# Attention scores in pieces of 256, 128 and 256 keys for each row half, in one run of 1280 columns

## The chip, the cores and the metric

The kernel runs on one core of a Trainium2 chip. The metric is the device time of one execution in microseconds, the median of several runs. All times here are microseconds unless marked ns.

## What is computed

Two layers of a hybrid trunk run over 128 context tokens and 512 latent tokens. Each layer has three token mixers side by side (grouped-query attention, gated linear attention, differential attention), a gated merge, and a feed-forward part. The change touches only the two attentions of the latent tokens, which read 640 keys each: the 512 latent ones, and 128 of a cache.

```python
def gqa_block(q, k, v):
    s = jnp.einsum('bqkgd,bskd->bkgqs', q, k).astype(jnp.float32) * (HEAD_DIM ** -0.5)
    p = jax.nn.softmax(s, axis=-1).astype(v.dtype)
    return jnp.einsum('bkgqs,bskd->bqkgd', p, v)

def diff_block(q, k, v, lam):
    s = jnp.einsum('bqhmd,bshmd->bhmqs', q, k).astype(jnp.float32) * (HEAD_DIM ** -0.5)
    p = jax.nn.softmax(s, axis=-1)
    p = p[:, :, 0] - lam * p[:, :, 1]
    return jnp.einsum('bhqs,bshe->bqhe', p.astype(v.dtype), v)
```

The order of the keys is free, as long as scores, probabilities and values use the same one.

## The kernel before

A layer runs through stages: the gated linear attention, the projections of the two attentions, the attention itself (`attention`, L1179), the merge and the feed-forward tail. A barrier parts the stages, and the attention runs once in each of the two layers.

The attention goes through 36 steps a layer (L1183 to L1187). For each of four tiles of 128 queries there are four pairs of a `gqa` and a `diff` step, then one step for the context tokens (`ctx gqa` or `ctx diff`). A step works on two heads or two maps at once: one takes rows 0 to 63 of the array (`low`), the other rows 64 to 127 (`high`), since a head has 64 channels. So 32 steps a layer, 64 in all, have full scores of 2 x 640 columns.

Each engine runs its own list of instructions in order and waits on semaphores:

- TensorE (L1286 to L1383): `scores(s)` at L1288 multiplies the queries by the keys into three PSUM banks, b, b+1 and b+2, of 512 columns each. Two sets of three banks take turns, so the scores of step s wait until the exponentials of step s-2 are done (L1292). Then come transposes of the probabilities (L1370), 10 blocks of 128 in a gqa step and 5 in a diff step, in chunks of up to four blocks through banks 6 and 7, and the products with the values of the step before (`values`, L1319: L1329 for gqa, L1333 for diff).
- VectorE (L1455 to L1551): `maximum(s)` at L1459 reduces the 2 x 640 scores to two row maxima (L1462); `weigh(s)` at L1468 divides by the sums for gqa (L1476, L1479), and for diff subtracts the second map, weighted, from the first (L1484 to L1495). It also copies some chunks and outputs out of PSUM (L1545, L1520).
- ScalarE (L1394 to L1453): `exp` at L1396, one activation per half over 640 columns (L1402), and copies of chunks out of PSUM (L1418, L1422).
- GpSimd multiplies outputs by a norm weight (L1392). SyncE issues the next layer's modulation weights and the next stage's first loads (L1262 to L1284).

The scores of a step are four matmuls before. Tiles 0 to 3 are the latent keys, `TT` is the cache:

```python
matmul(ps[:, b + 1, 0:P],     low,  TT).then_inc("tail_scored", 1)   # L1299
matmul(ps[:, b + 2, :],       high, 0:4)                             # L1301
matmul(ps[:, b, :],           low,  0:4)                             # L1303
pe.wait_ge("tail_scored", ...)                                       # L1305
matmul(ps[:, b + 1, 384:512], high, TT)                              # L1306
```

So each row half has a piece of 512 and one of 128 columns. Both halves write into bank b+1 (columns 0 to 127 and 384 to 511), and the wait at L1305 keeps the second of these from starting before the first has ended. The low scores lie in columns 0 to 639 of the set in key order 0, 1, 2, 3, cache; the high ones in columns 896 to 1535 in key order cache, 0, 1, 2, 3. `both` (L1247) describes the two runs, 896 apart. `KEYS` (L1176) holds the two orders, and since they differ, the diff step needs two VectorE instructions, one of 512 columns (L1492) and one of 128 (L1494).

Of the kernel before, what the change touches and what calls it, by code (L numbers as in the profile page):

```python
# [25 lines left out]
ALU = mybir.AluOpType  # L26
# [3 lines left out]
P = 128  # L30
# [4 lines left out]
TT = (SEQ + DEC) // P  # L35
CTX = TT - 1
# [3 lines left out]
T = 2 * HALF  # L40
HD = 64
# [1131 lines left out]
                            turn += 1  # L1173


KEYS = [[0, 1, 2, 3, TT], [TT, 0, 1, 2, 3]]  # L1176


def attention(nc, m, d, L, nxt):  # L1179
# [3 lines left out]
    steps = []  # L1183
# [25 lines left out]
    for s, kind in enumerate(kind_of):  # L1209
        of_step.append([])  # L1210
        n, o = e_blocks[kind], s - 1 if s else None
# [29 lines left out]
    def bank(c):  # L1241
        return m.ps[:, 6 + c % 2, :]
# [4 lines left out]
    def both(s):  # L1247

        flat_set = score_set(s)
        return bass.AP(flat_set.tensor, flat_set.offset, [list(flat_set.ap[0]), [896, 2], [1, T]])  # L1250

    def quad(s):

# [7 lines left out]
    with m.block() as block:  # L1261
# [24 lines left out]
        @block.tensor  # L1286
        def _(pe):
            def scores(s):  # L1288
                kind, qt, j = steps[s]
                b = 3 * (s % 2)  # L1290
                if s >= 2:
                    pe.wait_ge(m.sem("exp_done"), 2 * (s - 2) + 2)  # L1292
                low, high = slice(0, 64), slice(64, 128)
                if qt < CTX:
                    if kind == "gqa":
                        qb, pos, kb = j, POS[qt], ((8, 10), (10, 8))[j // 2]
                    else:
                        qb, pos, kb = 4 + j, qt, (j, j)
                    nc.tensor.matmul(m.ps[:, b + 1, 0:P], m.rq[low, qb, pos, :], m.kv[low, kb[0], TT, :],  # L1299
                                     start=True, stop=True).then_inc(m.sem("tail_scored"), 1)  # L1300
                    nc.tensor.matmul(m.ps[:, b + 2, :], m.rq[high, qb, pos, :],  # L1301
                                     m.kv[high, kb[1], 0:4, :].rearrange("p t c -> p (t c)"), start=True, stop=True)
                    nc.tensor.matmul(m.ps[:, b, :], m.rq[low, qb, pos, :],  # L1303
                                     m.kv[low, kb[0], 0:4, :].rearrange("p t c -> p (t c)"), start=True, stop=True)
                    pe.wait_ge(m.sem("tail_scored"), sum(x[1] < CTX for x in steps[:s + 1]))  # L1305
                    last = nc.tensor.matmul(m.ps[:, b + 1, 384:512], m.rq[high, qb, pos, :], m.kv[high, kb[1], TT, :],  # L1306
                                            start=True, stop=True)
                else:
                    for i in range(2):
                        for half, h in enumerate((low, high)):  # L1310
                            if kind == "ctx gqa":
                                qb, pos, kb = j + i, POS[CTX], ((8, 10), (10, 8))[j // 2][half]
                            else:
                                qb, pos, kb = 4 + j + i, CTX, j + i
                            last = nc.tensor.matmul(m.ps[:, b + 2 * half, i * P:(i + 1) * P], m.rq[h, qb, pos, :],
                                                    m.kv[h, kb, CTX, :], start=True, stop=True)
                last.then_inc(m.sem("scores"), 1)

            def values(s, out):  # L1319
                kind, qt, j = steps[s]  # L1320
                for c in of_step[s]:
                    if chunks[c][1]:
                        pe.wait_ge(*freed(c))
                eT = m.eT[:, s % 2, :, :]
                if kind == "gqa":
                    v = slice(j // 2 * HD, (j // 2 + 1) * HD)
                    for n in range(5):
                        for half in range(2):
                            last = nc.tensor.matmul(out[half * HD:(half + 1) * HD, 0:P], m.kv[:, 9, KEYS[half][n], v],  # L1329
                                                    eT[:, 5 * half + n, :], start=(n == 0), stop=(n == 4))  # L1330
                elif kind == "diff":
                    for n in range(5):
                        last = nc.tensor.matmul(out[:, 0:P], eT[:, n, :], m.kv[:, 4 + j, KEYS[0][n], :],  # L1333
                                                start=(n == 0), stop=(n == 4))
                elif kind == "ctx gqa":
                    v = slice(j // 2 * HD, (j // 2 + 1) * HD)
                    for i in range(2):
                        for half in range(2):
                            last = nc.tensor.matmul(out[half * HD:(half + 1) * HD, i * P:(i + 1) * P], m.kv[:, 9, CTX, v],
                                                    eT[:, 2 * half + i, :], start=True, stop=True)  # L1340
                else:
                    for i in range(2):
                        last = nc.tensor.matmul(out[:, i * P:(i + 1) * P], eT[:, i, :], m.kv[:, 4 + j + i, CTX, :],
                                                start=True, stop=True)
                return last

            scores(0)
            scores(1)
            def mod_pair(p, c):
                for i in range(2):  # L1350
                    j = 2 * p + i
                    pe.wait_ge(m.sem(f"mod_loaded{j % 4}"), 16 * (j // 4 + 1))
                    mod_groups(nc, m, m.modw[j % 4], 6 + c % 2, i).then_inc(m.sem("slab_used"), 1)

            for c in first_mods:
                mod_pair(chunks[c][3], c)
            for i in range(S + 2):
                if i == 0:
                    scores(2)
                s = i - 1  # L1360
                for c in of_step[s] if i else ():
                    first, n, o, mod, _, _, turn = chunks[c]
                    if c >= 2:
                        pe.wait_ge(*freed(c - 2))
                    if n:
                        parts = parts_of[kind_of[s]]
                        pe.wait_ge(m.sem("e_ready"), e_count[s] + min(parts, (first + n + 4) // 5))
                        for j in range(n):
                            b = first + j
                            last = nc.tensor.transpose(bank(c)[:, j * P:(j + 1) * P], m.e[:, s % 3, b * P:(b + 1) * P],  # L1370
                                                       m.cst[:, K_ID:K_ID + P])
                    if o is not None:
                        last = values(o, bank(c)[:, n * P:])
                    if turn is not None:
                        pe.wait_ge(*freed(mod_chunk[2 * turn + 1]))
                        for i in range(2):
                            last = turn_mod(nc, m, m.mrow[:, 2 * turn + i, :], 6 + c % 2, i * W256)
                    if mod is not None:
                        mod_pair(mod, c)
                    else:  # L1380
                        last.then_inc(m.sem("chunk_done"), 1)
                    if c == of_step[s][0] and i + 2 < S:
                        scores(i + 2)  # L1383
# [72 lines left out]
        def _(dve):  # L1456
# [11 lines left out]
            def weigh(s):  # L1468

                kind = kind_of[s]  # L1470
                a = m.a_st[:, s, :]
                e = m.e[:, s % 3, :]
# [10 lines left out]
                if kind == "diff":  # L1483
                    done = order.step(nc.vector.reciprocal(a[:, 4:6], a[:, 2:4]))  # L1484
                    dve.wait_ge(*done)
                    done = order.step(nc.vector.scalar_tensor_tensor(out=a[:, 6:7], in0=a[:, 2:3], scalar=m.nlam[:, L, 0:1],
                                                                     in1=a[:, 5:6], op0=ALU.mult, op1=ALU.mult))
                    dve.wait_ge(*done)


                    tail_, main = slice(T, T + P), slice(T + P, 2 * T)
                    nc.vector.scalar_tensor_tensor(out=e[:, 0:512], in0=e[:, main], scalar=a[:, 6:7], in1=e[:, 0:512],  # L1492
                                                   op0=ALU.mult, op1=ALU.add)
                    nc.vector.scalar_tensor_tensor(out=e[:, 512:T], in0=e[:, tail_], scalar=a[:, 6:7], in1=e[:, 512:T],  # L1494
                                                   op0=ALU.mult, op1=ALU.add).then_inc(m.sem("e_ready"), 1)  # L1495
                    return done
                a = quad_st(s)
                done = order.step(nc.vector.reciprocal(a[:, 8:12], a[:, 4:8]))
                dve.wait_ge(*done)
                if kind == "ctx gqa":  # L1500
# [5 lines left out]
                                                                 in1=a[:, 10:12], op0=ALU.mult, op1=ALU.mult))  # L1506
# [22 lines left out]
            for i in range(S + 2):  # L1529
# [4 lines left out]
                s = i - 1  # L1534
# [1887 lines left out]
```

## Time and profile before

| | us |
|---|---|
| three runs | 2391.0, 2390.71, 2385.99 |
| their median | 2390.71 |
| the profiled execution, its own time | 2387.86 |
| its span in the trace | 2386.1 |

The trace is of one execution; its span runs from the first to the last instruction, and 1.8 us of its own time lie around it. A float32 matmul shows as two records of TensorE and two weight loads, one for each of its two passes. PE is TensorE's matmul side, PEld its weight loads, DVE is VectorE, ACT ScalarE. The end of a matmul record is modelled, and records overlap: the time between the starts of two neighbours tells how fast TensorE takes them. The attention stage lies at 322 to 459 in the first layer and at 1497 to 1631 in the second.

### The profile page before, as it was taken

How to read it: one execution, taken by the hardware profiler on the slowest of the kernel's cores; microseconds unless marked ns; L12 is line 12 of the kernel's file. 1: busy time of each engine (PE TensorE's matmuls, PEld its weight loads, DVE VectorE, ACT ScalarE, POOL GpSimd, SP SyncE). 2: the span in 40 equal slices, each digit the busy share in tenths (PEclk: the TensorE clock that was granted, in tenths of full speed). 3: DMA queues.
4: the chain of work that ended last, by engine and by line, in shares of the span. 5: the costliest groups of instructions: out<-in, count | busy, mean ns of one | idle time of the engine just before them, and what ended most of it. 6: DMA issues, size and time to landing. Idle time of an engine off the chain costs nothing. (4 is left out here: it accounts for less than half of the span.)

```text
span 2386.1 us, 40526 instructions
## 1 busy us (share of the span) xinstructions
PE 2310.7 (97%) x16311; PEld 2139.7 (90%) x16311; DVE 1495.4 (63%) x2403; ACT 1065.7 (45%) x2121; POOL 194.7 (8%) x160
## 2 busy tenths in 40 slices
PE   7999999899999999999999999999999999999999
PEld 5877877799999999999997777778999999999998
DVE  5335568677664865747643565787676658467473
ACT  5433357644442642524346333674444345344252
POOL 1330000100003000000215200010000110000000
PEclk9999999999999999999999999999999999999999
DMA  9225440122225223232231163102222432323222
GB/s 299 96 68 172 143 152 28 45 80 80 75 94 159 63 79 88 81 98 68 93 125 53 51 199 120 33 1 71 80 80 80 159 81 73 105 62 98 65 73 84
DMA packets 246666, 224.01 MB, mean 94 GB/s; under 512 B 6945, under 2 KB 232305, under 8 KB 245969
## 3 DMA queue, kind: packets, MB, share of 16 engines
q1 hardware_dynamic: 242528, 219.25, 29.7%
q8 instruction: 131, 2.15, 0.4%
q0 software_dynamic: 480, 0.66, 0.3%
q10 hardware_dynamic: 3472, 1.52, 0.2%
q14 instruction: 55, 0.44, 0.1%
HBM read 211.70 MB, written 9.70 MB: 93 GB/s over the span
## 5 line engine op out<-in xcount | busy, mean ns | idle before, releaser
L2352 ACT ACTIVATE ring_high<-raw 128x512 fp32r<-128x512 f32 (+1 forms) x278 | 158.1, 609 | 250.0 <-PE ps L2706 150.4
L2492 DVE TENSOR_TENSOR ring_low<-raw,ring_high 128x512 fp32r<-128x512 f32 (+1 forms) x278 | 204.5, 761 | 69.3 <-ACT ring_high L2352 65.1
L2771 PE MATMUL ps<-hH,ring_low 128*128 128x320 f32 x640 | 197.9, 309 | 0.3
L2771 PE MATMUL ps<-hH,ring_high 128*128 128x320 f32 x640 | 197.8, 309 | 0.0
L2771 PE MATMUL ps<-hL,ring_high 128*128 128x320 f32 x640 | 197.8, 309 | 0.0
L1564 DVE SCALAR_TENSOR_TENSOR xT<-ps,mod,xT 128x512 f32<-128x512 f32 (+1 forms) x128 | 64.0, 545 | 193.4 <-PE ps L2706 193.4
L359 PE MATMUL ps<-wH,hL 128*128 128x512 f32 (+1 forms) x460 | 176.5, 384 | 5.2 <-DVE wL L871 2.6
L359 PE MATMUL ps<-wH,hH 128*128 128x512 f32 (+1 forms) x460 | 171.0, 372 | 0.0
L2706 PE MATMUL ps<-gH,ring_low 128*128 128x320 f32 x704 | 160.9, 310 | 0.3 <-DVE xT L1564 0.3
L2706 PE MATMUL ps<-gL,ring_high 128*128 128x320 f32 x704 | 160.4, 309 | 0.0
L2706 PE MATMUL ps<-gH,ring_high 128*128 128x320 f32 x704 | 160.3, 309 | 0.0
L2771 PE MATMUL ps<-t_high,ring_low 128*128 128x320 f32 x480 | 148.5, 309 | 1.8 <-ACT f_p L2396 1.8
L2771 PE MATMUL ps<-t_high,ring_high 128*128 128x320 f32 x480 | 148.3, 309 | 0.0
L2771 PE MATMUL ps<-t_low,ring_high 128*128 128x320 f32 x480 | 148.3, 309 | 0.0
L359 PE MATMUL ps<-wL,hH 128*128 128x512 f32 (+1 forms) x400 | 147.5, 369 | 0.0
L1462 DVE TENSOR_REDUCE a_st<-ps 128x2 f32<-128x1280 f32 x64 | 95.1, 1489 | 44.3 <-PE ps L1306 43.4
L2771 PEld LDWEIGHTS ps<-hH,ring_low 128*128 128x128 f32 x640 | 120.1, 188 | 0.7 <-issue 0.7
L2771 PEld LDWEIGHTS ps<-hL,ring_high 128*128 128x128 f32 x640 | 120.1, 188 | 0.0
L2771 PEld LDWEIGHTS ps<-hH,ring_high 128*128 128x128 f32 x640 | 120.1, 188 | 0.0
L2706 PEld LDWEIGHTS ps<-gH,ring_low 128*128 128x128 f32 x704 | 117.5, 188 | 0.5 <-DVE xT L1564 0.5
L2706 PEld LDWEIGHTS ps<-gH,ring_high 128*128 128x128 f32 x704 | 117.8, 188 | 0.0
L2706 PEld LDWEIGHTS ps<-gL,ring_high 128*128 128x128 f32 x704 | 117.7, 188 | 0.0
(384 smaller groups left out, 6194.8 us busy)
## 6 DMA issues: line engine op xcount, KB each, us to landing
raw<-in_w_in SPq DMA_DIRECT2D x56, 1024.0 KB, 5.4
raw<-in_w_ffn_in SPq DMA_DIRECT2D x88, 512.0 KB, 5.2
gmod<-in_w_mod SPq DMA_DIRECT2D x24, 1024.0 KB, 8.6
raw<-in_w_ffn_out SPq DMA_DIRECT2D x16, 1024.0 KB, 5.1
b_raw<-in_w_branch SPq DMA_DIRECT2D x22, 512.0 KB, 4.4
head_w<-in_w_mod SPq DMA_DIRECT2D x8, 1024.0 KB, 12.4
modw<-in_w_mod SPq DMA_DIRECT2D x8, 1024.0 KB, 7.6
raw<-in_w_out SPq DMA_DIRECT2D x8, 1024.0 KB, 5.8
```

Source lines behind the costliest of these rows:

```text
L359: last = nc.tensor.matmul(m.ps[:, bank, 0:cols], tok(a[:, k0 + k, :], tt), w[:, k, :], start=(k0 + k == 0 and q == 0), stop=(k0 + k == KT ...
L1462: ins = nc.vector.tensor_reduce(m.a_st[:, s, 0:2], both(s), AX.X, ALU.max, negate=True)
L1564: ins = nc.vector.scalar_tensor_tensor(out=seg, in0=src[c], scalar=g, in1=seg, op0=ALU.mult, op1=ALU.add)
L2352: nc.scalar.activation(ring_block(m.ring_high, b, src.shape[1], src.shape[2]), src, ACT.Copy).then_inc(m.sem("w_high"), 1)
L2492: nc.vector.tensor_tensor(ring_block(m.ring_low, b, nk, cols), src, ring_block(m.ring_high, b, nk, cols).bitcast(F32), ALU.subtract).then_ ...
L2706: last = nc.tensor.matmul(m.ps[:, bank + h, 0:HALF], w[:, kk, :], a[:, k, h * HALF:(h + 1) * HALF], start=(k == 0 and q == 0), stop=(k == ...
L2771: last = nc.tensor.matmul(m.ps[:, plan.banks[n, 0][BANK[what]], 0:HALF], w[:, k, :], a[:, k, :], start=(first and k == 0 and q == 0), stop ...
```

## The change

The two halves get the same order of keys, tiles 0, 1, cache, 2, 3. Each half's 640 scores are written as pieces of 256, 128 and 256 columns. The low run takes columns 128 to 767 of the set and the high one columns 768 to 1407, so that both form one run of 1280 columns. The matmuls go out in the order low 256 (bank b+1), high 256 (b+2), low 128 (b), high 128 (b+2), low 256 (b), a wait for the first of them, high 256 (b+1). A step has six matmuls and not four. The two VectorE instructions of a diff step become one of 640 columns. `KEYS` is one list for both halves.

```diff
-KEYS = [[0, 1, 2, 3, TT], [TT, 0, 1, 2, 3]]
+KEYS = [0, 1, TT, 2, 3]
...
-        return bass.AP(flat_set.tensor, flat_set.offset, [list(flat_set.ap[0]), [896, 2], [1, T]])
+        return bass.AP(flat_set.tensor, flat_set.offset + P, [list(flat_set.ap[0]), [T, 2], [1, T]])
...
-                    nc.tensor.matmul(m.ps[:, b + 1, 0:P], m.rq[low, qb, pos, :], m.kv[low, kb[0], TT, :],
-                                     start=True, stop=True).then_inc(m.sem("tail_scored"), 1)
-                    nc.tensor.matmul(m.ps[:, b + 2, :], m.rq[high, qb, pos, :],
-                                     m.kv[high, kb[1], 0:4, :].rearrange("p t c -> p (t c)"), start=True, stop=True)
-                    nc.tensor.matmul(m.ps[:, b, :], m.rq[low, qb, pos, :],
-                                     m.kv[low, kb[0], 0:4, :].rearrange("p t c -> p (t c)"), start=True, stop=True)
-                    pe.wait_ge(m.sem("tail_scored"), sum(x[1] < CTX for x in steps[:s + 1]))
-                    last = nc.tensor.matmul(m.ps[:, b + 1, 384:512], m.rq[high, qb, pos, :], m.kv[high, kb[1], TT, :],
-                                            start=True, stop=True)
+                    last_keys, cached, first_keys = slice(2, 4), slice(TT, TT + 1), slice(0, 2)
+
+                    def keys(rows, block, tiles, bank_, at):
+                        n = (tiles.stop - tiles.start) * P
+                        return nc.tensor.matmul(m.ps[:, bank_, at:at + n], m.rq[rows, qb, pos, :],
+                                                m.kv[rows, block, tiles, :].rearrange("p t c -> p (t c)"),
+                                                start=True, stop=True)
+
+                    keys(low, kb[0], last_keys, b + 1, 0).then_inc(m.sem("middle_scored"), 1)
+                    keys(high, kb[1], last_keys, b + 2, P)
+                    keys(low, kb[0], cached, b, 3 * P)
+                    keys(high, kb[1], cached, b + 2, 0)
+                    keys(low, kb[0], first_keys, b, P)
+                    pe.wait_ge(m.sem("middle_scored"), sum(x[1] < CTX for x in steps[:s + 1]))
+                    last = keys(high, kb[1], first_keys, b + 1, 2 * P)
...
-                            last = nc.tensor.matmul(out[half * HD:(half + 1) * HD, 0:P], m.kv[:, 9, KEYS[half][n], v],
+                            last = nc.tensor.matmul(out[half * HD:(half + 1) * HD, 0:P], m.kv[:, 9, KEYS[n], v],
...
-                        last = nc.tensor.matmul(out[:, 0:P], eT[:, n, :], m.kv[:, 4 + j, KEYS[0][n], :],
+                        last = nc.tensor.matmul(out[:, 0:P], eT[:, n, :], m.kv[:, 4 + j, KEYS[n], :],
...
-                    tail_, main = slice(T, T + P), slice(T + P, 2 * T)
-                    nc.vector.scalar_tensor_tensor(out=e[:, 0:512], in0=e[:, main], scalar=a[:, 6:7], in1=e[:, 0:512],
-                                                   op0=ALU.mult, op1=ALU.add)
-                    nc.vector.scalar_tensor_tensor(out=e[:, 512:T], in0=e[:, tail_], scalar=a[:, 6:7], in1=e[:, 512:T],
+                    nc.vector.scalar_tensor_tensor(out=e[:, 0:T], in0=e[:, T:2 * T], scalar=a[:, 6:7], in1=e[:, 0:T],
                                                    op0=ALU.mult, op1=ALU.add).then_inc(m.sem("e_ready"), 1)
```

## Rows read from the trace of the kernel before

**Rows 1.** The page's first part: busy us, share of the span, instructions.

```profile
PE 2310.7 (97%) x16311; PEld 2139.7 (90%) x16311; DVE 1495.4 (63%) x2403; ACT 1065.7 (45%) x2121; POOL 194.7 (8%) x160
```

**Rows 2.** Busy time in four stretches of the attention stages; columns in the first line.

```profile
core 0: us, PE busy (x) PEld busy (x) DVE busy (x) ACT busy (x) POOL busy (x), PEclk, DMA share, GB/s
...
340.00:430.00 90.00, 89.28 (x824) 68.47 (x822) 73.29 (x151) 65.25 (x192) 7.08 (x11) 1.00 0.13 42
430.00:462.00 32.00, 25.77 (x225) 20.52 (x226) 24.12 (x52) 22.92 (x70) 6.50 (x9) 0.99 0.00 1
...
1517.00:1593.00 76.00, 76.00 (x679) 60.28 (x677) 67.48 (x134) 59.67 (x178) 6.78 (x10) 1.00 0.01 2
1593.00:1630.00 37.00, 30.89 (x258) 23.62 (x258) 27.57 (x59) 25.46 (x78) 4.60 (x8) 1.00 0.00 1
```

**Rows 3.** The same for L1306 alone, in two of them (two records a step).

```profile
340.00:430.00 90.00, 8.38 (x44) 8.23 (x44) 1.00 0.13 42
...
1517.00:1593.00 76.00, 7.62 (x40) 7.48 (x40) 1.00 0.01 2
```

**Rows 4.** Timeline of PE over one step's scores: start, length, line, operation.

```profile
1530.00 0.37 PE L1299 MATMUL ps<-kv,rq 64*128 64x128 f32 x1
1530.01 0.69 PE L1301 MATMUL ps<-kv,rq 64*128 64x512 f32 x1
1530.22 0.27 PE L1299 MATMUL ps<-kv,rq 64*128 64x128 f32 x1
1530.33 0.59 PE L1303 MATMUL ps<-kv,rq 64*128 64x512 f32 x1
1530.54 0.59 PE L1301 MATMUL ps<-kv,rq 64*128 64x512 f32 x1
1530.76 0.59 PE L1303 MATMUL ps<-kv,rq 64*128 64x512 f32 x1
1530.97 0.38 PE L1306 MATMUL ps<-kv,rq 64*128 64x128 f32 x2
1531.28 0.33 PE L1370 MATMUL ps<-cst,e 128*128 128x128 f32 x1
```

**Rows 5.** Timeline of PE over the scores of a context step, and what follows.

```profile
349.45 0.71 PE L1315 MATMUL ps<-kv,rq 64*128 64x128 f32 x8
350.09 0.33 PE L1370 MATMUL ps<-cst,e 128*128 128x128 f32 x1
```

**Rows 6.** Timeline of the weight loads (PEld) in the step of rows 4.

```profile
1530.00 0.18 PEld L1299 LDWEIGHTS ps<-kv,rq 64*128 64x128 f32 x1 [0.17 <-issue]
...
1530.55 0.19 PEld L1306 LDWEIGHTS ps<-kv,rq 64*128 64x128 f32 x1
```

**Rows 7.** Timeline of all engines: the end of a step's scores, and the maximum behind it.

```profile
1591.07 0.38 PE L1306 MATMUL ps<-kv,rq 64*128 64x128 f32 x2
...
1591.50 1.49 DVE L1462 TENSOR_REDUCE a_st<-ps 128x2 f32<-128x1280 f32 x1
```

**Rows 8.** Timeline of all engines: a ScalarE copy that TensorE waits for; a diff step on VectorE.

```profile
1598.58 0.59 ACT L1418 ACTIVATE eT<-ps 128x512 f32<-128x512 f32 x1
1598.71 0.75 DVE L1492 SCALAR_TENSOR_TENSOR e<-e,a_st 128x512 f32<-128x512 f32 x1
...
1599.22 0.20 PEld L1370 LDWEIGHTS ps<-cst,e 128*128 128x128 f32 x2 [0.40 <-ACT eT L1418]
...
1599.38 0.35 DVE L1494 SCALAR_TENSOR_TENSOR e<-e,a_st 128x128 f32<-128x128 f32 x1
```

**Rows 9.** Groups by line: the shorter VectorE instruction of the diff steps.

```profile
L1494 DVE SCALAR_TENSOR_TENSOR e<-e,a_st 128x128 f32<-128x128 f32 x32 | 14.3, 446 | 0.0
```

**Rows 10.** Timeline near the end of the stage: a long VectorE instruction, two waits of TensorE.

```profile
1608.98 2.28 DVE L328 TENSOR_TENSOR wL<-raw,wH 128x2048 fp32r<-128x2048 f32 x1
...
1612.07 0.63 PE L1370 MATMUL ps<-cst,e 128*128 128x128 f32 x4 [0.51 <-ACT rq L1422]
...
1615.44 0.44 PE L1370 MATMUL ps<-cst,e 128*128 128x128 f32 x2 [0.88 <-ACT eT L1418]
```

## The prediction

> **What bounds the kernel now.** I read the page's first part, then the busy time by stretch over the two attention stages, then the timeline of single steps. The page says that PE is busy for 97% of the span [rows 1]. That is an average over five stages, and the ends of its records are modelled, so I looked at the attention alone. In 340 to 430 and 1517 to 1593 PE is busy for 89.28 of 90.00 and for 76.00 of 76.00 us, with VectorE at 73.29 and 67.48 [rows 2]. TensorE sets the pace there; VectorE is close behind, with some 10 to 20% to spare. Those stretches hold 44 + 40 records of L1306 [rows 3], so 42 of the 64 steps with full scores. At the end of each stage PE is busy for 25.77 of 32.00 and 30.89 of 37.00 us [rows 2]: there the engines wait for each other in a ring, as where TensorE stands 0.88 us until ScalarE has copied a chunk [rows 10]. What one step of scores costs TensorE is therefore the main price, and a saving on VectorE counts only near the ends.
>
> The timeline of one step shows what there is to gain. The scores start at 1530.00 and the next full-width instruction at 1531.28, so a step's scores take 1.28 us [rows 4]. A 512-column record is followed by its half's next after 0.43 us (L1303, 1530.33 to 1530.76), a 128-column one after 0.11 us. One half needs two passes of 640 columns, 2 x 0.43 + 2 x 0.11 = 1.07 us. Both halves do this at the same time: the low one runs L1299 and L1303, the high one L1301 and L1306, and they end together. The other 0.21 us lie ahead and behind, a first weight load (the first L1299 record is 0.37 and not 0.27 long) and the switch to full width. So the pieces of 512 and 128 already keep both halves busy, and there is nothing left to balance.
>
> **The change part by part.** *Six matmuls for four.* The columns stay 640 a half, so the stream stays 1.07 us. There are 12 records and 12 weight loads in a step and not 8. Does a load fit behind a 128-column record? The context steps answer it: eight records of 128 columns, alternating between the halves, take 350.09 - 349.45 = 0.64 us [rows 5], which is four times 0.107 for a half plus the same 0.21. Short pieces in turns cost nothing extra. I take 0; the bounds are 0 and the case of full exposure that is priced below.
>
> *The wait.* Before, the high tail waits for the low tail, which is the first, short piece: its second record ends at 1530.22 + 0.27 = 0.49 us after the step's start, and the waiting piece's first load goes at 0.55 [rows 4, 6]. That is just when the high half's buffer comes free anyway (its second record starts at 0.54), and its matmul is due only at 0.97. So the wait costs nothing now. After, the piece waited for is 256 columns long, and the waiting piece is 256 too. A record of 256 columns streams for 0.21 us, and lasts 0.38, between 0.27 and 0.59 [rows 4]. The low piece starts streaming at 0.11, its second record at 0.32, and ends at 0.32 + 0.38 = 0.70. The high half meanwhile does 256 and 128 columns in two passes, 0.11 + 0.43 + 0.21 = 0.75, and then has nothing but the waiting piece. After the release a load must go first. The release itself takes about 0.05: VectorE starts its maximum at 1591.50 after records that end at 1591.45 [rows 7], and TensorE's load goes at 1599.22 after a copy that ends at 1599.17 [rows 8]. The load delays the first matmul by 0.10 to 0.11 us [rows 4, 6]. So the last piece starts at 0.70 + 0.05 + 0.11 = 0.86 instead of 0.75, and the scores end **0.11 us later**, at 1.39. Queued behind the waiting instruction on TensorE are the transposes and value products of the step; they run at full width and could not start before both halves end in any case. VectorE's maximum waits for the same end. Bounds: 0 if the release comes by 0.64, so that the load is hidden; 0.23 if the release takes 0.09 and the whole 0.19 us of a load record [rows 6] counts. I take 0.11, since the 0.05 is seen twice.
>
> 42 steps in the stretches that TensorE sets give 42 x 0.11 = 4.6 us. For the other 22 I count half, 1.2 us: in the ring a later end of scores delays the maximum and all behind it, but where VectorE is held up by its own long instruction (2.28 us at 1608.98) or ScalarE is late [rows 10], it is hidden.
>
> *One VectorE instruction for two in a diff step.* The pair takes from 1598.71 to 1599.73, 1.02 us [rows 8]. From 0.35 at 128 columns and 0.75 at 512, 640 columns come to 0.75 + 128 x 0.40/384 = 0.89. That saves 0.13 us, at most 0.75 + 0.446 - 0.89 = 0.31 by the mean of the short one [rows 9], in 32 steps. It lies beside TensorE in the 42 steps, where VectorE is not late, and is worth nothing there. If TensorE's cover were gone it would be 32 x 0.13 = 4.2 us. Near the ends I count half of 11 diff steps, 11 x 0.13 / 2 = -0.7 us.
>
> *The rest.* The maximum and the exponentials read the same 1280 and 640 columns, from other addresses, over as many banks: 0. The order of the keys in the value products is an address: 0. No DMA, and nothing in the queues of SyncE and GpSimd, is moved. The stage ends in a barrier and the stages behind it are bound by TensorE as well, so a shift passes on.
>
> Sum: 4.6 + 1.2 - 0.7 = **+5.1 us**. On the profiled execution's own time, 2387.9, that is 2393.0. The median of the three runs is 2.8 above it; against that it is **2395.8**, and I give this one. A measurement of this kernel can tell about 0.2%, 4.8 us, from no change, so the forecast lies just beyond.
>
> **The rivals.** *The wait stays hidden (not slower).* If the second weight load may go ahead of the wait, or TensorE learns of its own records 0.1 us sooner than their modelled ends, the last piece starts at 0.75. It decides at 0.64 us after the step's start: a load by then costs nothing. Then only VectorE's saving is left, -0.7, at most -4.2: 2390.0, down to 2386.5. For it: the waiting piece's load at 0.55 came no later than its buffer, so the trace has no case where this wait was late. Against it: the loads of other waiting instructions start behind the release, as at 1599.22 [rows 8].
>
> *The halves don't run freely beside each other (faster).* If a record of one half could start only behind all earlier ones of the other, the low 512 piece would have to stand until the high one's second record starts, from 0.33 to 0.54, and equal pieces would win these 0.21 us back: 53 steps (42 and half of 22) x 0.21 = 11.1 less, with the 5.1 against it -6.0, so 2384.7. Rows 4 speak against it: the first record of L1303 starts at 1530.33, ahead of the second of L1301 at 1530.54, which the program issues earlier.
> The Trainium skill, in TensorE: Matmul & The Clock Gate, Part 3 (What overlaps and what doesn't), has this rule: matmuls start and end strictly in program order, whatever their row group. By that rule the change would be a gain; the trace disagrees, by the 0.21 us just named.
>
> *The short loads show after all (slower still).* If a load of 0.19 us can't hide behind a 128-column stream of 0.11, the two records behind each such stream stand 0.08 each: 53 x 0.16 = 8.5 more, 2404.3. Rows 5 speak against it.
>
> **How the numbers follow.** The exposed wait as forecast: 0.57, of which some seven in ten lie beyond 0.2%, since its size hangs on a release of 0 to 0.09 us (53 x 0.06 to 53 x 0.15 less 0.7, +2.5 to +7.3). The hidden wait: 0.27, nearly all of it within 0.2%. The ordered halves, or VectorE's saving in full: 0.09, faster. The short loads: 0.07, slower. So slower 0.40 + 0.07 = 0.47, same 0.17 + 0.25 = 0.42, faster 0.02 + 0.09 = 0.11. The range takes in the first two cases, 2390 to 2398, and the 2.5 us to either side by which the runs of one kernel differ (2386.0 to 2391.0), and on the upper side a part of the third: 2386.5 to 2401.5.
>
> **What would show it.** In the changed profile's timeline a step's scores should take 1.39 us from the first record to the first transpose, where 1.28 would mean that the wait is hidden. The first load of the last high piece should start some 0.05 us behind the end of the first low piece's second record, at about 0.75. Equal pieces of both halves should start within 0.01 us of each other up to there. VectorE should have one instruction of 0.89 us in each diff step. In the middle of the stage PE should stay without gaps and the steps should be 0.11 us longer. I am wrong if the stage is shorter: then either VectorE bound the middle, or the old pieces lost time that these rows don't show.

## The result, and the profile after

The change makes the kernel slower by some 0.2%: the medians of 20 runs each are 2394.21 us against 2389.94, and the ratio, estimated from all runs, is 1.0019 with a 95% interval of 1.0013 to 1.0025. By the medians that is 4.3 us, where 5.1 was forecast. The profiled execution of the changed kernel took 2390.2 us, with a span of 2388.4.

The page's first part of the changed kernel, which answers to [rows 1]:

```profile
PE 2316.9 (97%) x16567; PEld 2146.0 (90%) x16567; DVE 1489.3 (62%) x2371; ACT 1066.0 (45%) x2121; POOL 195.7 (8%) x160
```

There are 256 more PE records, four a step, and 32 fewer instructions on VectorE. PE is busy for 6.2 us more, VectorE for 6.1 less.

The busy time of the changed kernel in the four stretches of [rows 2], with the same columns:

```profile
340.00:430.00 90.00, 89.27 (x894) 69.42 (x891) 69.22 (x135) 63.56 (x187) 7.43 (x11) 1.00 0.13 42
430.00:462.00 32.00, 25.91 (x243) 20.82 (x242) 22.57 (x48) 22.61 (x69) 6.83 (x9) 1.00 0.01 2
...
1517.00:1593.00 76.00, 76.00 (x736) 60.98 (x732) 63.38 (x121) 59.04 (x174) 7.29 (x10) 1.00 0.01 2
1593.00:1630.00 37.00, 32.55 (x301) 25.12 (x299) 27.62 (x54) 25.17 (x75) 4.33 (x7) 1.00 0.01 2
```

TensorE still has next to no gaps in the middle (89.27 of 90.00 and 76.00 of 76.00), and VectorE falls from 73.29 to 69.22 and from 67.48 to 63.38 there. VectorE has more room, and TensorE sets the pace as before.

The timeline of PE in the changed kernel: one step's scores and the instruction behind them, and the scores sixteen full steps further on, with two context steps between. All six matmuls are issued from one helper, so they show as one line:

```profile
1530.04 1.45 PE L1303 MATMUL ps<-kv,rq 64*128 64x256 f32 x12
1531.42 0.33 PE L1376 MATMUL ps<-cst,e 128*128 128x128 f32 x1
...
1591.73 0.49 PE L1303 MATMUL ps<-kv,rq 64*128 64x256 f32 x2
```

The same later step in the kernel before:

```profile
1590.10 0.37 PE L1299 MATMUL ps<-kv,rq 64*128 64x128 f32 x1
```

A step's scores take 1531.42 - 1530.04 = 1.38 us, against 1.28 in [rows 4]. Sixteen steps take 61.69 us, against 60.10 from 1530.00 on: 0.10 more in each. That is the whole change in the middle of the stage.

Groups by line on VectorE, the changed kernel's diff instruction and its maximum (count, busy, mean ns, idle before):

```profile
L1468 DVE TENSOR_REDUCE a_st<-ps 128x2 f32<-128x1280 f32 x64 | 95.2, 1489 | 54.3 <-PE ps L1303 53.6
...
L1497 DVE SCALAR_TENSOR_TENSOR e<-e,a_st 128x640 f32<-128x640 f32 x32 | 28.3, 885 | 1.1
```

The same maximum in the kernel before:

```profile
L1462 DVE TENSOR_REDUCE a_st<-ps 128x2 f32<-128x1280 f32 x64 | 95.1, 1489 | 44.3 <-PE ps L1306 43.4
```

One instruction of 640 columns takes 885 ns, as worked out (0.89). What VectorE saves, it spends waiting for the scores: 53.6 us and not 43.4. Those 10.2 more come near the sum of the 6.1 by which it is less busy and the 4.5 by which the two stages grow (below).

The length of the stage is the finest measure of this change. It is taken here from the start of the first score record to the start of the last products with values. First layer, before:

```profile
322.59 0.34 PE L1299 MATMUL ps<-kv,rq 64*128 64x128 f32 x1 [0.95 <-PEq L272]
...
457.15 0.68 PE L1343 MATMUL ps<-kv,eT 128*128 128x128 f32 x4 [0.87 <-DVE rq L1520]
```

First layer, after:

```profile
319.80 2.51 PE L1303 MATMUL ps<-kv,rq 64*128 64x256 f32 x24 [0.95 <-PEq L272]
...
457.09 0.68 PE L1349 MATMUL ps<-kv,eT 128*128 128x128 f32 x4 [0.86 <-DVE rq L1523]
```

That is 134.56 us before and 137.29 after, 2.73 more. The second layer goes from 130.72 to 132.53, 1.81 more. Together that is 4.54 us, close to the 4.3 of the medians. The two traces' spans, 2386.1 and 2388.4, differ by only 2.3 us, largely because the changed kernel's first stage happened to start 2.79 us earlier (319.80 against 322.59), though nothing ahead of it was edited; the section on what was not expected comes back to this.

### The profile page after: what moved, and what is told of

The parts are those of the page before. It is cut to its first block and busy times, and to the rows that moved or that the text cites. A ratio compares the mean times of both kernels' runs of the same rounds, so it can differ in the third digit from the quotient of the medians.

```text
span 2388.4 us, 41006 instructions
## 1 busy us (share of the span) xinstructions
PE 2316.9 (97%) x16567; PEld 2146.0 (90%) x16567; DVE 1489.3 (62%) x2371; ACT 1066.0 (45%) x2121; POOL 195.7 (8%) x160
## 5 line engine op out<-in xcount | busy, mean ns | idle before, releaser
L1468 DVE TENSOR_REDUCE a_st<-ps 128x2 f32<-128x1280 f32 x64 | 95.2, 1489 | 54.3 <-PE ps L1303 53.6
```

Source lines behind the costliest of these rows:

```text
L1468: ins = nc.vector.tensor_reduce(m.a_st[:, s, 0:2], both(s), AX.X, ALU.max, negate=True)
```

## The experiments

The stage's length in all traces, taken in the same way (us). The last column is explained in the section on what was not expected.

| kernel | first layer | second layer | clock at the second layer's start |
|---|---|---|---|
| before | 134.56 | 130.72 | falls |
| changed | 137.29 | 132.53 | falls |
| e1, pieces marked | 137.28 | 132.50 | falls |
| e2, kernel before, pieces cut | 134.70 | 129.68 | stays |
| e3, diff step in two | 137.29 | 132.00 | stays |
| e4, wait hidden | 134.78 | 130.21 | falls |
| e5, release later | 143.70 | 137.62 | stays |
| e6, run from column 0 | 137.35 | 132.07 | stays |
| e7, wait hidden again | 134.77 | 129.74 | stays |
| e8, wait hidden, diff step in two | 134.80 | 129.76 | stays |

**e1: the changed kernel with each matmul on a line of its own.** The program is the same; the helper is written out, so that L1299 is the low piece of bank b+1, L1300 the high one of b+2, L1301 and L1302 the two of 128 columns, L1303 the last low and L1305 the last high piece.

```diff
-                    keys(low, kb[0], last_keys, b + 1, 0).then_inc(m.sem("middle_scored"), 1)
+                    nc.tensor.matmul(m.ps[:, b + 1, 0:256], m.rq[low, qb, pos, :], m.kv[low, kb[0], 2:4, :].rearrange("p t c -> p (t c)"), start=True, stop=True).then_inc(m.sem("middle_scored"), 1)
...
```

> The changed program, each of the six score matmuls on a line of its own, so that the trace tells them apart. Nothing else differs: 1.0013 to 1.0025 of the kernel before, as the change itself. If the wait costs the time, the first low piece's second record ends 0.70 us after the step's start, the first load of the last high piece goes at 0.75 and its first matmul at 0.86, and the five other pieces run as if there were no wait (low 256 in bank b from 0.75 on). If the short pieces cost it, gaps stand between the records of the 128-column pieces as well, and the last low piece starts later than 0.75.

Measured: 1.0019, interval 1.0010 to 1.0028. The timeline of PE over one step:

```profile
1535.39 0.48 PE L1299 MATMUL ps<-kv,rq 64*128 64x256 f32 x1
1535.40 0.48 PE L1300 MATMUL ps<-kv,rq 64*128 64x256 f32 x1
1535.71 0.38 PE L1299 MATMUL ps<-kv,rq 64*128 64x256 f32 x1
1535.72 0.38 PE L1300 MATMUL ps<-kv,rq 64*128 64x256 f32 x1
1535.93 0.27 PE L1301 MATMUL ps<-kv,rq 64*128 64x128 f32 x1
1535.94 0.27 PE L1302 MATMUL ps<-kv,rq 64*128 64x128 f32 x1
1536.04 0.27 PE L1301 MATMUL ps<-kv,rq 64*128 64x128 f32 x1
1536.05 0.27 PE L1302 MATMUL ps<-kv,rq 64*128 64x128 f32 x1
1536.15 0.38 PE L1303 MATMUL ps<-kv,rq 64*128 64x256 f32 x1
1536.16 0.47 PE L1305 MATMUL ps<-kv,rq 64*128 64x256 f32 x1
1536.37 0.38 PE L1303 MATMUL ps<-kv,rq 64*128 64x256 f32 x1
1536.47 0.38 PE L1305 MATMUL ps<-kv,rq 64*128 64x256 f32 x1
1536.77 0.33 PE L1368 MATMUL ps<-cst,e 128*128 128x128 f32 x1
```

The weight loads (PEld) of the two last pieces in the same step:

```profile
1536.04 0.19 PEld L1303 LDWEIGHTS ps<-kv,rq 64*128 64x128 f32 x1
1536.15 0.18 PEld L1305 LDWEIGHTS ps<-kv,rq 64*128 64x128 f32 x1
```

The awaited piece's second record ends at 1535.71 + 0.38 = 1536.09, 0.70 us after the step's start. The waiting piece's first load goes at 1536.15, 0.76. Its record starts at once but is 0.47 long instead of 0.38: its first 0.10 us are the load. The low half, which waits for nothing, had its load at 1536.04, a tenth earlier, and its second record starts at 1536.37, the high half's at 1536.47. Up to the wait, both halves run within 0.01 us of each other, and the 128-column pieces follow each other without a gap. So the lateness is the 0.10 us of the load: the release comes only when the piece is due, and leaves no time to hide it.

**e2: the pieces of the kernel before, cut.** Rival: more and shorter records or loads cost the time.

```diff
-                    nc.tensor.matmul(m.ps[:, b + 2, :], m.rq[high, qb, pos, :],
-                                     m.kv[high, kb[1], 0:4, :].rearrange("p t c -> p (t c)"), start=True, stop=True)
-                    nc.tensor.matmul(m.ps[:, b, :], m.rq[low, qb, pos, :],
-                                     m.kv[low, kb[0], 0:4, :].rearrange("p t c -> p (t c)"), start=True, stop=True)
+                    nc.tensor.matmul(m.ps[:, b + 2, 0:256], m.rq[high, qb, pos, :], m.kv[high, kb[1], 0:2, :].rearrange("p t c -> p (t c)"), start=True, stop=True)
+                    nc.tensor.matmul(m.ps[:, b, 0:256], m.rq[low, qb, pos, :], m.kv[low, kb[0], 0:2, :].rearrange("p t c -> p (t c)"), start=True, stop=True)
+                    nc.tensor.matmul(m.ps[:, b + 2, 256:512], m.rq[high, qb, pos, :], m.kv[high, kb[1], 2:4, :].rearrange("p t c -> p (t c)"), start=True, stop=True)
+                    nc.tensor.matmul(m.ps[:, b, 256:512], m.rq[low, qb, pos, :], m.kv[low, kb[0], 2:4, :].rearrange("p t c -> p (t c)"), start=True, stop=True)
...
```

> The kernel before with its two 512-column pieces cut into two of 256 each: six matmuls and twelve records a step as after the change, but banks, order of keys, wait and VectorE's two instructions as before. If the wait alone costs the time, nothing changes: a step's scores stay at 1.28 us, ratio 0.999 to 1.001. If more and shorter records or weight loads cost it, the scores take 1.38 us and the ratio is about 1.002.

Measured: 1.0000, interval 0.9991 to 1.0008. The timeline of PE, a step's first record, its last two, and what follows:

```profile
1533.66 0.37 PE L1299 MATMUL ps<-kv,rq 64*128 64x128 f32 x1
...
1534.64 0.27 PE L1305 MATMUL ps<-kv,rq 64*128 64x128 f32 x1
...
1534.75 0.27 PE L1305 MATMUL ps<-kv,rq 64*128 64x128 f32 x1
1534.95 1.38 PE L1331 MATMUL ps<-kv,eT 128*128 128x128 f32 x10
```

Twelve records a step, and still 1534.95 - 1533.66 = 1.29 us. Their number and length cost next to nothing: the first layer's stage is 134.70 us against 134.56, and 0.14 is a twentieth of the change's 2.73. This rival falls.

**e3: the diff step in two instructions again.** The changed kernel in the form of e1, with VectorE's saving taken back.

```diff
-                    nc.vector.scalar_tensor_tensor(out=e[:, 0:T], in0=e[:, T:2 * T], scalar=a[:, 6:7], in1=e[:, 0:T],
+                    nc.vector.scalar_tensor_tensor(out=e[:, 0:512], in0=e[:, T:T + 512], scalar=a[:, 6:7], in1=e[:, 0:512],
+                                                   op0=ALU.mult, op1=ALU.add)
+                    nc.vector.scalar_tensor_tensor(out=e[:, 512:T], in0=e[:, T + 512:2 * T], scalar=a[:, 6:7], in1=e[:, 512:T],
                                                    op0=ALU.mult, op1=ALU.add).then_inc(m.sem("e_ready"), 1)
```

> The changed kernel with the diff step's one VectorE instruction of 640 columns put back as two, of 512 and 128. If VectorE lies beside TensorE, the middle of the stage stays as it is, and only the ends can lose: 0 to 1 us over the changed kernel, ratio to the kernel before 1.0015 to 1.0025. If VectorE's saving had covered a good part of the wait, 3 to 4 us more than the changed kernel: 1.003 to 1.0035.

Measured: 1.0013, interval 1.0005 to 1.0022. That is just under the 1.0015 to 1.0025 expected and at the lower edge of the changed kernel's own interval, so the times show no loss. The first layer's stage is 137.29 us with two instructions and 137.29 with one: there the saving is worth nothing, at the ends of the stage as in its middle. The second layer's is judged by e8.

**e4 and e7: one order of keys, one VectorE instruction, and the wait hidden.** The awaited piece is the low one of 128 columns again, and the high half has 256 and 128 columns to do before the waiting piece.

```diff
-KEYS = [0, 1, TT, 2, 3]
+KEYS = [0, 1, 2, 3, TT]
...
-        return bass.AP(flat_set.tensor, flat_set.offset + P, [list(flat_set.ap[0]), [T, 2], [1, T]])
+        return bass.AP(flat_set.tensor, flat_set.offset, [list(flat_set.ap[0]), [768, 2], [1, T]])
...
+                    nc.tensor.matmul(m.ps[:, b + 1, 0:128], m.rq[low, qb, pos, :], m.kv[low, kb[0], TT:TT + 1, :].rearrange("p t c -> p (t c)"), start=True, stop=True).then_inc(m.sem("middle_scored"), 1)
+                    nc.tensor.matmul(m.ps[:, b + 2, 0:256], m.rq[high, qb, pos, :], m.kv[high, kb[1], 2:4, :].rearrange("p t c -> p (t c)"), start=True, stop=True)
+                    nc.tensor.matmul(m.ps[:, b, 0:512], m.rq[low, qb, pos, :], m.kv[low, kb[0], 0:4, :].rearrange("p t c -> p (t c)"), start=True, stop=True)
+                    nc.tensor.matmul(m.ps[:, b + 2, 256:384], m.rq[high, qb, pos, :], m.kv[high, kb[1], TT:TT + 1, :].rearrange("p t c -> p (t c)"), start=True, stop=True)
                     pe.wait_ge(m.sem("middle_scored"), sum(x[1] < CTX for x in steps[:s + 1]))
+                    last = nc.tensor.matmul(m.ps[:, b + 1, 256:512], m.rq[high, qb, pos, :], m.kv[high, kb[1], 0:2, :].rearrange("p t c -> p (t c)"), start=True, stop=True)
```

> Another layout with one order of keys (0, 1, 2, 3, cache) for both halves and one VectorE instruction: low 128 and 512 as before, high 256 (bank b+2), 128 (b+2), 256 (b+1), runs 768 columns apart. The waiting high piece is due at 0.75 us and the piece it waits for, 128 columns, ends at 0.49, so load and release are hidden. If the wait costs the time, a step's scores take 1.28 us again, and with VectorE's shorter instruction the kernel comes out at 0.9990 to 1.0000 of the kernel before, 5 us under the changed one. If equal or short pieces cost it, or the one order of keys, it stays at about 1.002.

> The layout with the hidden wait (e4) once more, for its interval: 0.9985 to 1.0000 of the kernel before.

Measured: 0.9992, interval 0.9983 to 1.0001, and again 0.9993, 0.9984 to 1.0001. The timeline of PE in e4, where L1299 is awaited and L1304 waits:

```profile
1535.60 0.37 PE L1299 MATMUL ps<-kv,rq 64*128 64x128 f32 x1
...
1535.81 0.27 PE L1299 MATMUL ps<-kv,rq 64*128 64x128 f32 x1
...
1536.14 0.38 PE L1302 MATMUL ps<-kv,rq 64*128 64x128 f32 x2
1536.35 0.59 PE L1301 MATMUL ps<-kv,rq 64*128 64x512 f32 x1
1536.36 0.59 PE L1304 MATMUL ps<-kv,rq 64*128 64x256 f32 x2
1536.88 0.87 PE L1367 MATMUL ps<-cst,e 128*128 128x128 f32 x6
```

The waiting piece starts at 0.76 us, when it is due, and the step's scores take 1.28 us. With the one order of keys and the one VectorE instruction kept, the 2.7 us of the first layer are gone (134.78 and 134.77). But the layout gains nothing on the kernel before either: 134.56 and 134.70 (e2) in the first layer, and 129.74 against 129.68 (e2) in the second where the clock stays. Both intervals reach just above 1, and the traces show no time won, so I don't call it faster.

**e5: the release later.** The suspected cost, tripled: the low 128 columns go ahead of the awaited piece. The helper is written out, as in e1.

```diff
-                    keys(low, kb[0], last_keys, b + 1, 0).then_inc(m.sem("middle_scored"), 1)
-                    keys(high, kb[1], last_keys, b + 2, P)
-                    keys(low, kb[0], cached, b, 3 * P)
...
+                    nc.tensor.matmul(m.ps[:, b, 384:512], m.rq[low, qb, pos, :], m.kv[low, kb[0], TT:TT + 1, :].rearrange("p t c -> p (t c)"), start=True, stop=True)
+                    nc.tensor.matmul(m.ps[:, b + 2, 128:384], m.rq[high, qb, pos, :], m.kv[high, kb[1], 2:4, :].rearrange("p t c -> p (t c)"), start=True, stop=True)
+                    nc.tensor.matmul(m.ps[:, b + 1, 0:256], m.rq[low, qb, pos, :], m.kv[low, kb[0], 2:4, :].rearrange("p t c -> p (t c)"), start=True, stop=True).then_inc(m.sem("middle_scored"), 1)
...
```

> The changed kernel with the low half's 128-column piece issued ahead of the low piece that is waited for (order: low 128, high 256, low 256 in bank b+1, high 128, low 256, wait, high 256). The awaited piece then ends 0.21 us later, at 0.91 after the step's start; load at 0.96, last high piece's first matmul at 1.07 and not 0.75, so a step's scores take 1.60 us, 0.32 more than before. If the exposed wait goes to the end in full in the 42 steps that TensorE sets and by half in the other 22, 42 x 0.32 + 22 x 0.16 = 17 us more than the kernel before: ratio 1.0065 to 1.0075. If it is hidden elsewhere in the ring, under 1.004.

Measured: 1.0063, interval 1.0049 to 1.0077, from four runs, so 15 us with 12 to 18; the ratio is just under the 1.0065 to 1.0075 expected, and its interval takes them in. The timeline of PE over one step; L1301 is the awaited piece and L1305 the waiting one:

```profile
380.79 0.37 PE L1299 MATMUL ps<-kv,rq 64*128 64x128 f32 x1
...
381.33 0.38 PE L1301 MATMUL ps<-kv,rq 64*128 64x256 f32 x1
...
381.76 0.70 PE L1305 MATMUL ps<-kv,rq 64*128 64x256 f32 x2
382.39 0.33 PE L1368 MATMUL ps<-cst,e 128*128 128x128 f32 x1
```

The waiting piece's weight loads:

```profile
381.76 0.29 PEld L1305 LDWEIGHTS ps<-kv,rq 64*128 64x128 f32 x2
```

The awaited piece ends at 381.71, 0.92 us after the step's start, the waiting piece's load goes at 0.97, and the scores take 1.60 us, as worked out. The stage is 143.70 us in the first layer, 9.1 more than before, and 137.62 in the second, 7.9 more than the 129.7 of e2, e7 and e8: 17.0 in all. The 42 steps in the middle make 42 x 0.32 = 13.4 of that, the other 22 make 3.6, so on average each of them passes on 0.16 of its 0.32: half.

**e6: a run without a gap, in unequal pieces.** Is it the equal pieces or the run?

```diff
-KEYS = [0, 1, TT, 2, 3]
+KEYS = [0, 1, 2, 3, TT]
...
-        return bass.AP(flat_set.tensor, flat_set.offset + P, [list(flat_set.ap[0]), [T, 2], [1, T]])
+        return bass.AP(flat_set.tensor, flat_set.offset, [list(flat_set.ap[0]), [T, 2], [1, T]])
...
+                    nc.tensor.matmul(m.ps[:, b + 1, 0:128], m.rq[low, qb, pos, :], m.kv[low, kb[0], TT:TT + 1, :].rearrange("p t c -> p (t c)"), start=True, stop=True).then_inc(m.sem("middle_scored"), 1)
+                    nc.tensor.matmul(m.ps[:, b + 2, 0:128], m.rq[high, qb, pos, :], m.kv[high, kb[1], 3:4, :].rearrange("p t c -> p (t c)"), start=True, stop=True)
+                    nc.tensor.matmul(m.ps[:, b, 0:512], m.rq[low, qb, pos, :], m.kv[low, kb[0], 0:4, :].rearrange("p t c -> p (t c)"), start=True, stop=True)
+                    nc.tensor.matmul(m.ps[:, b + 2, 128:256], m.rq[high, qb, pos, :], m.kv[high, kb[1], TT:TT + 1, :].rearrange("p t c -> p (t c)"), start=True, stop=True)
                     pe.wait_ge(m.sem("middle_scored"), sum(x[1] < CTX for x in steps[:s + 1]))
+                    last = nc.tensor.matmul(m.ps[:, b + 1, 128:512], m.rq[high, qb, pos, :], m.kv[high, kb[1], 0:3, :].rearrange("p t c -> p (t c)"), start=True, stop=True)
```

> One run of 1280 columns as in the change, but from column 0 and in unequal pieces: low 128 (bank b+1) and 512, high 128 and 128 (b+2) and 384 (b+1), order of keys 0, 1, 2, 3, cache. The awaited piece ends at 0.49, load at 0.54, and the waiting piece is due at 0.53: the gap is again 128 columns, since the two pieces that share a bank add up to 512 in any run without a gap. If the wait is the cause, 1.39 us a step and a ratio of 1.001 to 1.003, as the change. If the equal pieces are the cause, 1.28 us and 1.000.

Measured: 1.0008, interval 0.9999 to 1.0017, under what was expected, and by the times alone it could be either. The timeline of PE tells them apart; L1299 is awaited and L1304 waits:

```profile
381.14 0.37 PE L1299 MATMUL ps<-kv,rq 64*128 64x128 f32 x1
...
381.35 0.27 PE L1299 MATMUL ps<-kv,rq 64*128 64x128 f32 x1
...
381.69 0.57 PE L1304 MATMUL ps<-kv,rq 64*128 64x384 f32 x1
...
382.11 0.48 PE L1304 MATMUL ps<-kv,rq 64*128 64x384 f32 x1
382.52 0.88 PE L1367 MATMUL ps<-cst,e 128*128 128x128 f32 x6
```

The waiting piece's weight loads:

```profile
381.68 0.29 PEld L1304 LDWEIGHTS ps<-kv,rq 64*128 64x128 f32 x2
```

The awaited piece ends at 381.62, 0.48 us after the start, and the load goes at 0.54, where the matmul itself was due at 0.53. The waiting piece's first record is 0.57 us long and its second 0.48: the load's 0.10 again. The scores take 1.38 us, and the stages are 137.35 and 132.07 us, as in e1 and e3. So unequal pieces in a run without a gap cost the same 0.10: two pieces that share a bank add up to 512 columns, each half has 640, and the awaited piece is always only 128 columns ahead. That the ratio lies nearer to 1 than the stages do is within the runs' spread.

**e8: the hidden wait, with the diff step in two instructions.** The edit of e3 on the kernel of e4 and e7.

> The layout with the hidden wait, but the diff step's VectorE work in two instructions of 512 and 128 columns. Against e7 this is VectorE's saving alone: if it is worth something near the ends of the stage, 0.5 to 2 us slower than e7 and equal to the kernel before (0.9995 to 1.0005); if it is worth nothing, equal to e7.

Measured: 0.9995, interval 0.9986 to 1.0004. The stages are 134.80 and 129.76 us, against 134.77 and 129.74 in e7: VectorE's saving is worth 0.05 us in all, which is next to nothing.

## Why the prediction was right, and where it was not

- *What bounds the kernel.* Right. TensorE has next to no gap in the middle of the stage before or after, and what a step's scores cost it goes to the end 1 to 1 there: 1.59 us in sixteen steps.
- *Six matmuls for four cost nothing.* Right, shown by e2: twelve records, and the same time within 0.14 us of the first layer's stage.
- *The wait.* Right in its mechanism, shown by e1, e4 and e5: end at 0.70, load at 0.76, lateness 0.10, which is the term that was put at 0.11. The release took 0.05 to 0.06 us in e1, e5 and e6; for the 0.09 that set the upper bound no row was given. In the middle that is 42 x 0.10 = 4.2 us, not 4.6.
- *The other 22 steps.* Put at half, 1.2 us. The stage grows by 2.73 us in the first layer and, where the clock stays, by 132.0 - 129.7 = 2.3 in the second, 5.0 in all; less 4.2 that leaves 0.8, so about a third passed on and not half. In e5, with three times the lateness, half passes on. It is not the same in both layers: in the second, the whole 2.3 us are there by the start of the fifth full step from the end (1600.42 - 1500.02 = 100.40 us into the stage in e3, 1597.11 - 1499.04 = 98.07 in e2), so the last five hide all of it, while in the first layer they pass on 0.3.
- *One VectorE instruction for two.* The instruction takes 0.89 us as worked out, but the step that failed is "Near the ends I count half of 11 diff steps": it is worth next to nothing there too, by e3 against e1 (137.29 and 137.28) and e8 against e7 (0.05 us over both layers, where 0.7 was counted). VectorE only waits longer for the scores.
- *The sum.* 4.2 + 0.8 + 0 = 5.0 at an equal clock, against 5.1; the two profiled executions differ by 4.5 in the stage, since the clock at the second layer's start cost the kernel before some 0.5 us more, and the medians by 4.3. The first two terms were 0.4 too high each and the third took off 0.7 too much, so that the sum comes this close is in part luck. The range takes in the hidden wait as well, so the time alone does not decide between the two; the 1.38 us of a step's scores do.
- *The rivals.* The hidden wait is not what happens here, since the load goes at 0.76 us (e1) and would have had to go by 0.64; e4 makes it happen by another layout. The short loads fall with e2. The ordered halves fall with the result and with [rows 4]. The Trainium skill's rule in TensorE: Matmul & The Clock Gate, Part 3 (What overlaps and what doesn't), that matmuls start and end in program order, disagrees with the 0.21 us of [rows 4] only if each record counts as a matmul. Whole matmuls start in that order in rows 4, and read so the rule would have foreseen no gain from the change. But they don't always end in it: in e4 the high piece of 128 columns, L1302, ends at 1536.14 + 0.38 = 1536.52 by the modelled ends, 0.42 us ahead of the low one of 512, L1301 (1536.35 + 0.59 = 1536.94), that was issued before it.
- Why there is a wait at all no run here shows, since none was made without it; so it stays open whether the shared bank by itself would hold the later piece back as long as the semaphore does. The Trainium skill, in TensorEngine Tiling (Array Packing), Gotcha 1: PSUM Pressure, says that different row tiles cannot access the same PSUM bank at the same time.

## What to carry to other kernels

Before a layout is evened out, add up what each half of the array does at the same time: pieces of 512 and 128 in opposite order were balanced already. A wait between two pieces of one engine is free only while the awaited piece ends early enough for the release and a weight load to fit ahead of the due time; here they took 0.16 us from the end of its last record, and moving the wait from a short first piece to an equal one cost 0.10 us in a step's scores, 5.0 us over both stages. An instruction saved on an engine that waits for the bound engine turned into waiting here.

## What was not expected

At the start of the second layer's attention TensorE's granted clock falls in some executions and not in others, with the same work: e4 and e7 are one program, and it falls in e4 and not in e7. The third step's first record in the kernel before, and the busy time in 3 us from 0.73 us behind it (the clock is the third number from the end):

```profile
1502.27 0.58 PE L1299 MATMUL ps<-kv,rq 64*128 64x128 f32 x1 [2.19 <-ACT e L1402]
...
1503.00:1506.00 3.00, 3.00 (x14) 1.84 (x12) 1.42 (x2) 0.77 (x2) 0.00 (x0) 0.56 0.74 258
```

The same in e7:

```profile
1504.00 0.37 PE L1299 MATMUL ps<-kv,rq 64*128 64x128 f32 x1 [2.19 <-ACT e L1399]
...
1504.73:1507.73 3.00, 3.00 (x24) 1.99 (x21) 2.48 (x5) 1.55 (x5) 0.00 (x0) 1.00 0.93 313
```

In the kernel before the clock is at its lower level, 1.2 of 2.4 GHz, for most of these 3 us, after TensorE had stood for 2.2 us waiting for the first exponentials. In e7 TensorE had stood just as long, and the clock stays at its upper level; what makes the difference, no run here shows. Of the traces, those with the fall have a second layer 0.5 us (132.50 and 132.53 against 132.00 and 132.07, and e4's 130.21 against e7's 129.74) to 1 us longer (130.72 against 129.68). That is up to a quarter of the change itself, so what the change costs the second layer's stage is worked out above from traces in which the clock stays.

The first scores start anywhere from 319.80 us (changed) to 325.39 us (e7) after the span's start, 5.6 us apart, though nothing ahead of the stage was edited. The first layer's stage behind it then agrees to 0.07 us among the four traces with an exposed wait of 0.10, and to 0.24 among the five with none. So a stage's length in one trace settles a tenth of a microsecond a step, where the twenty runs give an interval 3 us wide.
